# A step of a hybrid decoder layer on one core: 68 beats for attention and 37 for routing

## The diff under test

Constants and the table of beats change, and no instruction's work. The merge begins at beat 68, routing at 91 for most of its pieces. The prompt tiles' branch B heads begin eleven beats apart, and the sample turn's sequences seven beats apart, with the values one beat later in each. The first pass over the first half of the key scores comes one beat ahead of the second, at beat 90; two passes share a beat at the start of the search, the last two picks share one, and so do the choice of the indices and the gates. The indices are chosen at beat 126 and were at 124. The quarters of the input projection are spread to fit.

```diff
-MERGE_AT = 62
-PE_GAPS = (65, 68, 74, 75, 81)
-KEYS_AT = 85
+MERGE_AT = 68
+PE_GAPS = (71, 74, 80, 81, 87)
+KEYS_AT = 91
...
-            quarter_beats = [b for b in range(2, MERGE_AT, 2)] + [b for b in range(MERGE_AT, KEYS_AT, 3)] + [b for b in range(KEYS_AT, KEYS_AT + 26)]
-            quarter_beats += [BEATS + b for b in range(MERGE_AT)] + [BEATS + b for b in range(MERGE_AT + 1, MERGE_AT + 20, 2)]
-            quarter_beats += [BEATS + b for b in range(KEYS_AT, KEYS_AT + 40)]
-            quarter_beats += sorted([2 * BEATS + b for b in range(JOIN_0 + 1, MERGE_AT)] + [2 * BEATS + b for b in (20, 30, 40)])
+            quarter_beats = [b for b in range(2, MERGE_AT - 6, 2)] + [b for b in range(MERGE_AT, KEYS_AT, 3)] + [b for b in range(KEYS_AT, KEYS_AT + 26)]
+            quarter_beats += [BEATS + b for b in range(MERGE_AT - 2)] + [BEATS + b for b in range(MERGE_AT + 1, MERGE_AT + 20, 2)]
+            quarter_beats += [BEATS + b for b in range(KEYS_AT, KEYS_AT + 36)]
+            quarter_beats += [2 * BEATS + b for b in range(JOIN_0 + 1, MERGE_AT - 3)]
...
             for u in range(HA, 8):
-                b = 21 + 9 * (u - HA)
+                b = 21 + 11 * (u - HA)
...
-            at(57, "gates")
-            at(61, "o_b")
+            at(63, "gates")
+            at(67, "o_b")
...
-            at(60, "norm_o", of=sample_pieces)
-            at(61, "scale_o", of=sample_pieces)
+            at(66, "norm_o", of=sample_pieces)
+            at(67, "scale_o", of=sample_pieces)
...
             for b in range(NB_DEC + 1):
-                c = 9 + 6 * b
+                c = 8 + 7 * b
...
-                    at(c + 5, "d_value", b, of=sample_pieces)
+                    at(c + 6, "d_value", b, of=sample_pieces)
...
                 for k in range(5):
                     for q in range(4):
-                        at(KEYS_AT + 4 * k + q, "key", k, q, of=pieces)
-                at(KEYS_AT + 20, "pair_1", of=pieces)
+                        at(KEYS_AT - 1 + max(4 * k + q - 1, 0), "key", k, q, of=pieces)
+                at(KEYS_AT + 18, "pair_1", of=pieces)
                 for n in range(10):
-                    at(KEYS_AT + 21 + n, f"pair_{n // 2 + 2}", n % 2, of=pieces)
-                at(KEYS_AT + 31, "places", of=pieces)
-                at(KEYS_AT + 32, "bits", of=pieces)
+                    at(KEYS_AT + 19 + n, f"pair_{n // 2 + 2}", n % 2, of=pieces)
+                at(KEYS_AT + 29, "places", of=pieces)
+                at(KEYS_AT + 30, "bits", of=pieces)
                 for n in range(5):
-                    at(KEYS_AT + 33 + n, "pick", n, of=pieces)
-                at(KEYS_AT + 39, "choose", of=pieces)
-                at(KEYS_AT + 40, "gate", of=pieces)
+                    at(KEYS_AT + 31 + min(n, 3), "pick", n, of=pieces)
+                at(KEYS_AT + 35, "choose", of=pieces)
+                at(KEYS_AT + 35, "gate", of=pieces)
```

## What the kernel has to compute

```python
[qa|ka|va|qb|kb|vb|ga|gb] = rms_norm(h) @ w_in                 # 1024 -> 5120
o_a = (softmax(q1 k1 + bias) - lam * softmax(q2 k2 + bias)) @ va   # branch A, 4 heads
a   = sigmoid(z) * prod_{s<j<t} (1 - sigmoid(z_tj))            # branch B, 8 heads, stick-breaking
o_b = a @ vb
h = h + (sigmoid(ga) * (norm(o_a) @ w_pa) + sigmoid(gb) * (o_b @ w_pb)) @ w_o
q = rms_norm(h) @ w_q                                          # 8 heads x 2 halves of 64
s = einsum(q, sub_keys)                                        # 128 scores per half
top_s, top_i = top_k(s, 16); cand = top_s[0][:, None] + top_s[1][None, :]
best_s, best_j = top_k(cand, 16); idx = ...                    # 8 heads x 16 experts per token
act = gelu(einsum('td,thkd->thk', xn, u_tab[idx]))
h = h + einsum('thk,thkd->td', softmax(best_s) * act, v_tab[idx])
y = rms_norm(h)
```

## Baseline

| | |
|---|---|
| median of three runs | 3809.92 us |
| the profiled execution's own time, and its span | 3808.57 us, 3806.6 us |
| TensorE (PE) busy | 2879.1 us, 76% |
| VectorE (DVE) busy | 2660.4 us, 70% |
| GpSimd (POOL) busy | 2346.2 us, 62% |
| ScalarE (ACT) busy | 924.8 us, 24% |
| bytes moved | 1359.62 MB, mean 357 GB/s |
| indirect gathers of u, of v | 1088, 1088 |
| mean granted TensorE clock | 0.914 of full speed |
| chain that ended last, largest shares | POOL 21%, PE 21%, DMA 18%, issue 16%, DVE 12% |

### Its profile

One profiled execution on the slowest core, in us unless ns is written; L12 is line 12 of the kernel. 1 busy time (PEld: TensorE's weight loads), 2 busy tenths in 40 slices (PEclk: granted clock), 3 DMA queues, 4 the chain that ended last, 5 costly groups with the idle time before them and its releaser, 6 DMA issues.

```text
span 3806.6 us, 28653 instructions
## 1 busy us (share of the span) xinstructions
PE 2879.1 (76%) x7810; PEld 1305.8 (34%) x7810; DVE 2660.4 (70%) x5556; ACT 924.8 (24%) x1844; POOL 2346.2 (62%) x2214
## 2 busy tenths in 40 slices
PE   7989889788886687668777777777687767776645
PEld 5644333233332332333234323432243223322211
DVE  4215878798787677777768677867696766667664
ACT  5322211121113211331123122312241223312110
POOL 0001666676576766676677666766676667667775
PEclk9999999898998899889998999889988988989878
DMA  7445999999999999999999999999999999999998
GB/s 245 176 145 175 354 419 416 409 404 418 418 393 353 391 414 353 356 375 405 351 362 367 409 372 348 348 404 379 348 340 388 377 375 388 334 389 348 362 362 312
DMA packets 404600, 1359.62 MB, mean 357 GB/s; under 512 B 47540, under 2 KB 51764, under 8 KB 403291
## 3 DMA queue, kind: packets, MB, share of 16 engines
q0 software_dynamic: 315616, 1148.34, 78.7%
q1 hardware_dynamic: 62162, 163.81, 11.5%
q10 hardware_dynamic: 26664, 45.64, 3.2%
HBM read 1329.82 MB, written 27.80 MB: 357 GB/s over the span
## 4 chain that ended last, share of the span: by engine, by line
POOL 21%; PE 21%; DMA 18%; issue 16%; DVE 12%; another core or an unknown queue 3%; ACT 3%; SPq 2%; DVEq 0%; ACTq 0%; POOLq 0%
POOL t_ring L1255 21%; DMA t_ring<-in_peer_v,t_idx 7%; PE ps L1344 7%; DMA t_ring<-in_peer_u,t_idx 6%; PE ps L1508 6%; PE ps L1492 5%; DVE t_ring L2060 5%; DVE t_acc L2081 2%; DMA t_big<-in_peer_w_query 2%; DMA t_big<-in_w_out 2%; PE ps L1283 1%; PE ps L1314 1%; DMA keyT<-in_cache_k_sb 1%; ACT t_pTr L1535 1%
## 5 line engine op out<-in xcount | busy, mean ns | idle before, releaser
L1508 PE MATMUL ps<-t_ring,t_diag 128*128 128x512 f32 (+1 forms) x2472 | 1319.8, 664 | 507.5 <-DMA t_ring<-in_peer_v,t_idx 432.2
L1255 POOL DMA_INDIRECT t_ring<-in_peer_u,t_idx x1088 | 1150.9, 1058 | 838.1 <-issue 303.5
L1255 POOL DMA_INDIRECT t_ring<-in_peer_v,t_idx x1088 | 1178.3, 1083 | 463.9 <-issue 292.2
L2060 DVE CUSTOM_DVE_ANT_0 t_ring<-t_ring,ps 128x1024 f32<-128x1024 f32 x960 | 1161.3, 1213 | 319.8 <-DMA t_ring<-in_peer_u,t_idx 263.7
L1508 PEld LDWEIGHTS ps<-t_ring,t_diag 128*128 128x128 f32 (+1 forms) x2472 | 462.4, 203 | 1242.6 <-DMA t_ring<-in_peer_v,t_idx 735.1
L2081 DVE SCALAR_TENSOR_TENSOR t_acc<-t_ring,t_wgt,t_acc 128x1024 f32<-128x1024 f32 x469 | 603.2, 1286 | 129.8 <-DMA t_ring<-in_peer_v,t_idx 105.1
L1492 PE MATMUL ps<-val,keyT 128*128 128x512 f32 x800 | 386.2, 619 | 49.2 <-DMA val<-in_w_in 37.1
L1344 PE MATMUL ps<-t_big,t_pTr 128*128 128x512 f32 x696 | 344.1, 639 | 56.1 <-DMA t_big<-in_w_out 19.0
L1700 ACT ACTIVATE t_diag<-ident,t_wgt 128x128 f32<-128x128 f32 x583 | 218.8, 397 | 549.0 <-PE ps L1508 228.0
L1535 ACT COPY t_pTr<-ps 128x512 f32<-128x512 f32 (+3 forms) x216 | 110.7, 512 | 594.0 <-PE ps L1283 376.1
L1492 PEld LDWEIGHTS ps<-val,keyT 128*128 128x128 f32 x800 | 150.9, 197 | 224.2 <-issue 174.2
(11 more groups left out here) (229 smaller groups left out, 2257.9 us busy)
## 6 DMA issues: line engine op xcount, KB each, us to landing
t_big<-in_peer_w_query SPq DMA_DIRECT2D x72, 512.0 KB
t_big<-in_w_out SPq DMA_DIRECT2D x65, 512.0 KB
val<-in_w_in ACTq DMA_DIRECT2D x52, 512.0 KB
wraw<-in_w_in SPq DMA_DIRECT2D x40, 512.0 KB, 5.3
t_ring<-in_peer_u,t_idx POOLq DMA_INDIRECT x1088
t_ring<-in_peer_v,t_idx POOLq DMA_INDIRECT x1088
t_big<-in_w_proj_sb SPq DMA_DIRECT2D x19, 512.0 KB
proj_d<-val ACTq DMA_DIRECT2D x36, 256.0 KB
```

Of the source, the lines that this page charges most:

```text
L1255: pool.indirect_dma_start(row(kind, e, s), None, table, bass.IndirectOffsetOnAxis(ap=idx[:, e % 2, s:s + 1], axis=0)).then_inc(s_ring[g % ...
L1508: m = nc.tensor.matmul(ps[0:n, c, :], diag[:, v_place[e, s] % NDG, 0:n], row("v", e, s)[:, c * CH:(c + 1) * CH], start=v_first(e, s), stop ...
L2060: nc.vector.tensor_tensor_reduce(out=row("u", e, s), in0=row("u", e, s), in1=x_row, scale=1.0, scalar=0.0, op0=ALU.mult, op1=ALU.add, accu ...
```

## On the chip

Slower: a run takes 1.2% more time than it did.

The changed kernel takes 3852.59 us (3844.57 to 3872.58 over nine runs) where the kernel before takes 3809.81 us (3799.03 to 3821.26 over ten): a ratio of 1.0121, interval 1.0101 to 1.0141, so some 46 us slower (43 by the two medians). The profiled execution took 3864.08 us, 12 us over the median; differences of a few us between single profiles are read with that in mind.

The account below looks back on a forecast made before the run. Each beat was bound by the slowest of gathers, bytes or row's consumer. Attention's gain of 4 to 7 us less routing's 1 to 2 netted 3 to 5 per later turn, about 25 off 3810: 3785 us, range 3740 to 3825.

Parts of the forecast that it names:

- The floor and the diagnosis: Expert-row beats: slowest of gathers, bytes or row's consumer sets the length; floor 2.49 us, against 2.92 to 3.54 seen.
- ring of nine rows: Buffer for gathered u and v rows from the second turn on; a row frees only once VectorE or TensorE used it.
- The step that failed: Attention: wider head spacing recovers a tenth to a fifth of 0.57 us per beat over some 62 beats, 4 to 7 us per turn.
- the prediction's own rival: Attention and routing: DMA queues already limit the gathers; part of the 3830 us case; slower by over 0.3% had chance 0.17.
- the denser routing: Routing with six beats fewer but the same VectorE work, some 30 us; charged 1 to 2 us per turn.
- The strongest way to the other side: DMA-limited gathers, denser routing stalling the ring, later indices holding u gathers 2 us a turn: 3830 us; slower over 0.3%: 0.17.

## Looking back

### Why the prediction was wrong

The forecast was 3785 us, faster; the measured time is 3852.59 us, slower by 1.2%.

*The floor and the diagnosis.* It said that a beat of expert rows lasts as long as the slowest of gathers, bytes and the row's consumer, through a ring of nine rows, with the gathers' own pace of 2.49 us per beat as the floor. The traces bear the floor out: 1.24 to 1.25 us from one gather to the next where nothing holds them, and 2.95 us per beat in attention and 3.04 and 3.01 in the rest of the turn, before and after. Which of the three sets these 3 us is not shown.

*The step that failed* is "heads stall the ring in bursts, and more room between them takes part of these waits away", worth 4 to 7 us per turn. In attention it is worth nothing. The time of attention above the floor is 25.8 us a turn in the kernel before and 28.6 in the changed one, where it should have fallen. A beat of attention takes 2.95 us with the heads nine beats apart in 56 beats (the kernel before), 2.95 with them eleven apart in 62 beats (the changed kernel), and 2.95 with them nine apart and six beats left nearly bare (the spacing alone undone, ratio 1.0125 against 1.0121). Waits per beat did not thin out as the work was spread, and the six nearly bare beats took 3.08 us each. The windows of the kernel before pointed that way: 3.06 us per beat in attention and 2.92 in routing, nearly the same, although the work in them is quite unlike. Had heads alone set the pace, the two should have differed more. This last is an argument, and no run shows what the common pace is: the prediction's own rival, gathers already limited by the DMA queues in both stages, was not tested.

*Routing.* The prediction charged the denser routing 1 to 2 us a turn. Routing's joined table alone, on the kernel before, measured a ratio of 1.0010 (0.9990 to 1.0030), some 4 us in all or half a microsecond a turn, so the charge was on the high side.

*The main cause* of the measured loss, which the prediction did not have at all, is where the merge comes to lie. With both attention tables put back and only the merge and routing six beats later (merge at 68), the kernel is still at 1.0092 (1.0071 to 1.0114): 0.8%, some 31 us of the 46, above routing's joined table alone. That the same share acts in the changed kernel is taken from this difference. The traces of three kernels on one chip fit it: turns 1 to 7 take 2761.4 us with routing's joined table alone, 2788.2 with the merge at 68 and the heads eleven apart, and 2795.7 with the heads nine apart (the first of these profiles ran 12 us under its median). It is no price per beat: three beats later (merge at 65) measured 0.9991 (0.9977 to 1.0006). Nor is it mainly the end of routing one beat ahead of the next tile: the merge at 65 with that late end measured 1.0026, the merge at 68 with an early end 1.0110, on the same chip. In that pair GpSimd waits longer on VectorE's dots, 195.7 us against 162.5, and VectorE waits longer for TensorE ahead of three merge steps, 171.0 us against 127.6. In the changed kernel these three waits are only 132.9 us, 118.2 before, so there the loss must show in part elsewhere. What the merge meets at 68 and not at 65 stays open. Twelve of the twenty v rows that moved to VectorE are not it (undone: 1.0158, no gain), and moving the rows under the merge gave 1.0061 (1.0032 to 1.0091), which decides nothing.

*The second cause* is one fixed point in the sample turn. The loads of its gates follow stores that the change moved three beats later, while ScalarE's use of them stayed at beat 40. ScalarE waited 20.1 us there, VectorE 23.7 and TensorE 23.6 behind it, and GpSimd issued nothing for 22.8. With that use at beat 50 the sample turn fell from 465.5 to 451.6 us and the ratio to 1.0087 (1.0067 to 1.0108), some 13 us. The diff shows the misfit without any trace: one entry of the sample turn's table moved, its neighbour did not.

*A third one shows in the trace alone.* Nearly all of turn 0 passes before the first gather, and the wider spacing only lengthens the chain of heads: first dot at 371.8 us, at 363.0 before, at 363.4 with the spacing undone. That run's time did not fall with it; VectorE's waits ahead of the three merge steps grew in it by 19 us. The shares are differences of ratios with intervals of about 0.002 each, and they overlap: both attention tables undone gave 0.3% in all, which holds the gates and turn 0 together.

*The strongest way to the other side* was named as the denser routing and indices that come two beats later holding the next tile's first gather, 3830 us. The sign came out so, and two of its reasons did not: routing's table alone cost nothing clear of noise, and GpSimd waited for indices once in the whole run, before the first tile, in both kernels (191.1 and 197.1 us).

### What to carry to other kernels

Before giving one stage more slots of a shared schedule, compare the time per slot of both stages: where it is the same with unlike work, a common pace is the likelier reading, and here moving slots bought nothing. When a table of steps moves, list the fixed entries that use what moved entries produce or load; one entry left behind on an in-order engine stopped four engines here. And a schedule's shift can be free at three beats and dear at six: time the intermediate size before crediting the rest of the change with the loss.

### What the runs showed of the hardware

The kernel before took 3781.50 us in the median on one chip and 3798.74 to 3810.64 on the others, so chips differ by up to 0.8%, as much as the effect in question; only ratios to a run beside it could be compared. One chip that was used twice gave 3807.77 and 3806.07 us. On ScalarE the sigmoid of the gates is preceded by a table load of 1.28 us in both timelines shown.
